# Own rows' squares summed on VectorE, and new places for four groups of transfers, in a hybrid attention layer on eight cores

## What was changed

The squares of the own and near rows are added by VectorE into wsq_sum, slice by slice, and TensorE sums them over the 128 partitions once, at the last Q step. The ring wsq has four places, wsq_sum takes the fifth. SyncE asks for key tile i + 3 at IK i, where it was i + 2, and for four at the start; the five own tiles are asked for at q7 (behind q7's own tile), where it was S4. The memory rows' pieces go to O0, O5, O10, O16; TA's groups to O38, O46, MK0 + 1 and MK0 + 7 steps, their masks six steps behind; TB to MK0 + 13 steps.

```diff
-NSQ = 5
+NSQ = 4
-AHEAD_AT = AT["S", S_EARLY - 2]
+AHEAD_AT = AT["q", S_EARLY + 1]
-PIECE_AT = [AT["O", i] for i in (2, 8, 14, 20)]
+PIECE_AT = [AT["O", i] for i in (0, 5, 10, 16)]
-TA_AT = [AT["O", i] for i in (18, 22, 26, 30)]
+TA_AT = [AT["O", 38], AT["O", 46], M0 + 1, M0 + 7]
-TB_AT = AT["O", 36]
+TB_AT = M0 + 13
...
+        wsq_sum = at("wsq_sum", [P, 384], F32, RH + 16 * KB + NSQ * 1536)
...
-                if kind == "IK" and 0 < i < KT - 2:
-                    x_tile(i + 2)
+                if kind == "IK" and 0 < i < KT - X_LEAD:
+                    x_tile(i + X_LEAD)
...
-                    for k in range(3):
+                    for k in range(X_LEAD + 1):
                         x_tile(k)
...
             def xw_square(k):
-                if k >= NSQ:
-                    act.wait_ge(s.w_used, AT["Q", k - NSQ] + 1)
-                act.activation(wsq[:, k % NSQ, :], xw_raw[:, k % NXW, :], ACT.Square).then_inc(s.wsq_done, 1)
+                if k > NSQ:
+                    act.wait_ge(s.wsq_added, k - NSQ)
+                dst = wsq_sum[:, :] if k == 0 else wsq[:, k % NSQ, :]
+                act.activation(dst, xw_raw[:, k % NXW, :], ACT.Square).then_inc(s.wsq_done, 1)
...
+            def wsq_add(k):
+                dve.wait_ge(s.wsq_done, k + 1)
+                if k >= 2:
+                    dve.wait_ge(s.wsq_added, k - 1)
+                dve.tensor_tensor(wsq_sum[:, :], wsq_sum[:, :], wsq[:, k % NSQ, :], ALU.add).then_inc(s.wsq_added, 1)
...
                 if kind == "Q" and i + NW - 1 < KT:
                     xw_low(i + NW - 1)
                 if kind in ("Q", "IK"):
                     split(n)
+                if kind == "Q" and i + NW - 1 < KT:
+                    wsq_add(i + NW - 1)
...
-                pe.wait_ge(s.wsq_done, k + 1)
-                if k == 0:
+                if k == KT - 1:
+                    pe.wait_ge(s.wsq_added, KT - 1)
                     pe.wait_ge(s.ident_ready, 2)
-                for b in range(3):
-                    last = pe.matmul(bank[5][:, b:b + 1], wsq[:, k % NSQ, P * b:P * b + P], ones[:, 0:1], start=start and b == 0, stop=stop and b == 2)
+                    for b in range(3):
+                        last = pe.matmul(bank[5][:, b:b + 1], wsq_sum[:, P * b:P * b + P], ones[:, 0:1], start=True, stop=True)
```

More of the change, by code:

```diff
@@ L264, in __init__ @@
         self.wsq_done = sem("wsq_done")
+        self.wsq_added = sem("wsq_added")
         self.wms_done = sem("wms_done")
@@ L1224, in _ @@
                 low(k)
+                if k > 0:
+                    wsq_add(k)
             for n, (kind, i) in enumerate(PLAN):
@@ L1513, in first_projections @@
                 for c, rows in enumerate(groups):
-                    three([bank[2 + c][:, 0:256]], *rows, [hi], [lo], start, stop)
-                pe.wait_ge(s.wsq_done, k + 1)
-                if k == 0:
+                    last = three([bank[2 + c][:, 0:256]], *rows, [hi], [lo], start, stop)
+                if k == KT - 1:
+                    pe.wait_ge(s.wsq_added, KT - 1)
                     pe.wait_ge(s.ident_ready, 2)
-                for b in range(3):
-                    last = pe.matmul(bank[5][:, b:b + 1], wsq[:, k % NSQ, P * b:P * b + P], ones[:, 0:1], start=start and b == 0, stop=stop and b == 2)
+                    for b in range(3):
+                        last = pe.matmul(bank[5][:, b:b + 1], wsq_sum[:, P * b:P * b + P], ones[:, 0:1], start=True, stop=True)
                 return last
```

## The computation

```
hn   = rms_norm(x, g_norm);  proj = hn @ w_in
A = sliding-window attention (16 heads, 2 key heads, window of two chunks back, sinks, T5 bias)
B = sparse attention: indexer scores -> top 256 keys per row -> attention over those (4 heads, T5 bias)
C = cross attention into rms_norm(mem, g_mem) @ w_mem_kv (4 heads)
y = concat[A, B, C] * silu(gate);  out = rms_norm(x + y @ w_out, g_final)
rms_norm(v, g) = v * rsqrt(mean(v*v) + eps) * g
```

## Baseline

| what | us |
|---|---|
| three runs: median (lowest to highest) | 478.68 (474.37 to 491.04) |
| the profiled execution | 475.93 |
| its span on the slowest core, core 1 | 474.1 |
| spans of the eight cores | 462.5 to 474.1 |
| TensorE busy, core 1 | 443.2 (93%) |
| VectorE busy | 324.7 (68%) |
| ScalarE busy | 284.6 (60%) |
| GpSimd busy | 88.7 (19%) |
| moved by the DMA engines | 106.08 MB, mean 224 GB/s |

### Its profile

One profiled execution on the slowest core, in us unless ns is written; L12 is line 12 of the kernel. 1 busy time (PEld: TensorE's weight loads), 2 busy tenths in 40 slices (PEclk: granted clock), 3 DMA queues, 4 the chain that ended last, 5 costly groups with the idle time before them and its releaser, 6 DMA issues. The chain is left out here.

```text
span 474.1 us, 7164 instructions; the slowest of 8 cores (462.5 to 474.1 us)
## 1 busy us (share of the span) xinstructions
PE 443.2 (93%) x2626; PEld 387.2 (82%) x2626; DVE 324.7 (68%) x641; ACT 284.6 (60%) x439; POOL 88.7 (19%) x44
## 2 busy tenths in 40 slices
PE   5999989968999999899899899999997999999992
PEld 5898969957788888688687689989886899999971
DVE  2776799923449875479799997765696954434485
ACT  5887798723435564559757956565568844433363
POOL 0000000000004776765577100000400000000000
PEclk8999988876778888778899999999998999999998
DMA  8999369855937899999778874454574799642842
GB/s 207 318 321 323 121 186 242 256 195 104 185 127 237 259 279 267 267 272 312 250 228 299 307 237 169 156 179 126 167 267 150 233 255 388 237 159 90 324 164 89
DMA packets 39493, 106.08 MB, mean 224 GB/s; under 512 B 5090, under 2 KB 14578, under 8 KB 39458
## 3 DMA queue, kind: packets, MB, share of 16 engines
q1 hardware_dynamic: 38258, 102.92, 70.0%
q10 hardware_dynamic: 1200, 2.70, 1.9%
HBM read 103.85 MB, written 3.39 MB: 226 GB/s over the span
## 5 line engine op out<-in xcount | busy, mean ns | idle before, releaser
L790 ACT ACTIVATE w_hi<-w_raw 128x1024 fp32r<-128x1024 f32 (+1 forms) x136 | 143.0, 1059 | 97.4 <-PE bank L1479 56.9
L1103 DVE TENSOR_TENSOR w_lo<-w_raw,w_hi 128x1024 fp32r<-128x1024 f32 (+1 forms) x104 | 133.0, 1284 | 88.7 <-ACT w_hi L790 88.4
L730 POOL TENSOR_TENSOR w_lo<-w_raw,w_hi 128x1024 fp32r<-128x1024 f32 x32 | 76.7, 2408 | 179.8 <-DVE w_lo L1103 159.5
L1475 PE MATMUL bank<-w_hi,own_hi 128*128 128x512 f32 (+1 forms) x160 | 57.7, 411 | 8.1 <-DVE w_lo L1103 4.5
L1479 PE MATMUL bank<-w_hi,own_lo 128*128 128x512 f32 (+1 forms) x160 | 55.0, 395 | 0.0
L1477 PE MATMUL bank<-w_lo,own_hi 128*128 128x512 f32 (+1 forms) x160 | 54.8, 393 | 0.0
L1475 PEld LDWEIGHTS bank<-w_hi,own_hi 128*128 128x128 f32 x160 | 31.3, 206 | 17.4 <-POOL w_lo L730 6.5
L1475 PE MATMUL bank<-q_hi,hn_hi 128*128 128x256 f32 (+2 forms) x128 | 43.4, 339 | 0.0
L1477 PE MATMUL bank<-q_lo,hn_hi 128*128 128x256 f32 (+2 forms) x128 | 41.0, 321 | 0.0
L1479 PE MATMUL bank<-q_hi,hn_lo 128*128 128x256 f32 (+2 forms) x128 | 41.0, 320 | 0.0
L1156 DVE TENSOR_SCALAR_CACHE_REDUCE count_junk<-W,cand 128x1024 bf16<-128x1024 f32 x31 | 39.5, 1273 | 0.5
(11 more groups left out here) (260 smaller groups left out, 940.5 us busy)
## 6 DMA issues: line engine op xcount, KB each, us to landing
w_raw<-w_stream SPq DMA_DIRECT2D x105, 512.0 KB, 5.1
w_raw<-w_stream SPq DMA_DIRECT2D x16, 514.0 KB, 7.6
x_raw<-x_turned SPq DMA_DIRECT2D x16, 512.0 KB, 5.3
w_raw<-x_rows SPq DMA_DIRECT2D x16, 512.0 KB, 5.9
wk_raw<-w_stream SPq DMA_DIRECT2D x16, 256.0 KB, 6.0
xw_raw<-x_near_turned SPq DMA_DIRECT2D x16, 192.0 KB, 6.6
xn_raw<-mem_rows ACTq DMA_DIRECT2D x4, 512.0 KB, 6.8
memT_raw<-mem_turned SPq DMA_DIRECT2D x16, 128.0 KB, 3.0
```

What stands on the lines that cost most here:

```text
L730: pool.tensor_tensor(w_lo[:, ring_of(t), 0:w], raw_of(t, 0, w), w_hi[:, ring_of(t), 0:w].bitcast(F32), ALU.subtract)\
L790: act.activation(w_hi[:, ring_of(t), 0:w], raw_of(t, 0, w), ACT.Copy).then_inc(s.w_high, 1)
L1103: dve.tensor_tensor(dst, raw, hi.bitcast(F32), ALU.subtract).then_inc(s.w_low_dve, 1)
L1475: pe.matmul(d, hi, r, start=start, stop=False)
```

## On the chip

The edit saved 3.3% of the run time.

| | median of the runs, us | lowest to highest |
|---|---|---|
| before | 477.46 (4 runs) | 474.37 to 491.04 |
| changed | 461.04 (4 runs) | 459.3 to 483.54 |

The ratio is 0.9665, 95% interval 0.9587 to 0.9743: by the medians the change takes 16.4 us off. The highest run of either kernel, and a fifth one of the changed kernel at 469.0 us, fell in a state in which one die runs longer at a lower clock, and are left out of the ratio. The profiled execution took 461.01 us, its slowest core, core 7, spans 459.2. TensorE is busy for 416.5 us of that (91%), VectorE for 332.4 (72%).

The account below looks back on a forecast made before the run. Mid-kernel, core 1 was held by its clock, core 3 by the late DMA, ScalarE, GpSimd, TensorE chain. Core 1 lost 2.0, 6.0, 2.0 (465.9), core 3 2.0, 8.4, 6.0 (458.1); their middle is 462 us, range 451 to 473.

Parts of the forecast that it names:

- Squares: Q steps: moving own-row square sums from TensorE to VectorE gains 2.0 us, bounds 0 and 4.
- Three chains end together: Before the own rows' root: ScalarE, VectorE and TensorE finish near 59 us, so relieving TensorE alone leaves it waiting.
- first rival: Q steps: the own-row squares give back their full 8.7 us, making 455 us; chance 0.07.
- The last key rows: Before query tile 6: reordered requests remove TensorE's wait and slow restart, 6.0 us on core 1, 8.4 on core 3.
- fifth rival: Last key rows: request order changes nothing because tile 15 waits for its slot, making 469 us; chance 0.05.
- no wait before query tile 6: Index stage, a sign of being right: TensorE's idle of 4.34 us there (core 3: 6.7) is gone.
- Own tiles ten us later: Behind query tile 7: own tiles asked for about 10 us later still land in time, the first at 103.
- fourth rival: Own tiles land behind ScalarE's turn: 499 us if four wait, 471 if one; chance 0.04 of ending slower.
- Tables late: Own rows, 160 to 225 us: moving TA and TB later gains 2 us on core 1, 6 on core 3.
- second rival: Middle of the own rows gives nothing, as own tiles fill the engines or GpSimd's pass binds: 466 us; chance 0.16.
- Memory pieces: Own rows: memory rows start two to four tiles earlier but stay in that stage; no separate gain was credited.
- third rival: 80 to 235 us: TensorE without pauses gets the low clock on every core, 466 up to 470 us; chance 0.12.

Follow-up runs that it names:

- third set: Last four follow-up kernels, run on one chip beside the kernel before (472.72 us, 11 runs): the changed kernel as it is and with one part taken back at a time.
- g3: Changed kernel with the squares summed on TensorE at every Q step as before: 466.40 us, ratio 0.9842 to the kernel before.
- g2: The changed kernel itself, run again for comparison on one chip: 461.36 us, ratio 0.9757 to the kernel before.
- f4: Kernel before with only the five own tiles' requests moved to q7: 467.48 us, ratio 0.9852.
- f5: Kernel before with only the key tiles asked for one step earlier: 470.67 us, ratio 0.9888.
- g1: Changed kernel with the key tiles' requests as before, own tiles still at q7: 461.63 us, ratio 0.9764 to the kernel before.
- e1: Kernel before with only the squares summed on VectorE: 472.04 us, ratio 0.9879.
- e4: Kernel before with only the memory rows' pieces asked for earlier: 477.09 us, ratio 1.0001.
- f2: Changed kernel with each query tile asked for one place earlier: 460.57 us, ratio 0.9726 to the kernel before.
- g4: Changed kernel with TA and TB loaded early as before: 466.08 us, ratio 0.986 to the kernel before.
- e3: Kernel before with only TA and TB loaded late: 476.83 us, ratio 0.9932.
- second set: Middle four follow-up kernels, run on another chip beside the kernel before (473.22 us, 7 runs): request-order parts alone, and two further edits of the changed kernel.

## Looking back

### Why the prediction was right, and where a term missed

**The time.** 462.0 was forecast, 461.04 measured; the third set has 461.36. That it is so close is in part luck. The sum was the middle between core 1 (465.9) and core 3 (458.1). In the profiled execution these two came out, with the 1.8 us outside the span, near 455.5 and 449.7, some 8 to 10 us below, and the time was set by core 7, for which no term was worked out. The gain over the kernel before is less certain than the time after: 16.4 us in the result, 11.4 in the third set, because the kernel before took 477.46 and 472.72. And the parts don't match as well as the sum.

**Squares: the mis-sized term.** The step said 2.0 us, bounds 0 and 4; measured were 5.8 alone (interval 2.9 to 8.7) and 5.0 on top of the rest (4.0 by the ratios). Its local figures held nearly: a Q step of 2.26 us for 2.4, an add of 0.47 from start to start for 0.5, VectorE as the new bound, the idle time of 5.1 us shortly behind the last Q step. What failed was the count of steps in which TensorE paced the others. The prediction took the distance from tile 7 at 26.78 to tile 15 at 47.64 in one execution, in which the inputs had run late and ScalarE was still catching up at 2.06 us a step until 34 us; eight steps of 2.4 against that gave 1.7. In the profiled execution of the changed kernel it came out near that: the root is at 57.7 in the mean, 59.3 before, so 1.6 us. But of the seven profiled kernels with the squares on TensorE that of before has the earliest root (59.3 to 61.0, mean 60.4), and of the six with VectorE's adds and the root in its old place the changed kernel has the latest (56.2 to 57.7, mean 56.7); by the means the root moved 3.7 us. In g3 the inputs were in time (core 6 makes no catch-up step at 2.06 from 22 us on), and from there to g2 the root moved 4.7 us (60.8 to 56.1). "Three chains end together" was read as three independent ones. Two of them were held by TensorE, as the brackets at 46.55 ("PE bank L1519") said. The first rival (the full 8.7) doesn't hold either: TensorE arrives 8.5 us earlier (60.5 to 52.0), waits some 5 for bq (5.1 on core 1 of g2), and the stage ends 4.4 earlier.

**The last key rows: right by themselves, open in the whole.** 6.0 and 8.4 us were forecast for cores 1 and 3; f4 measured 7.0 (interval 4.2 to 9.8), with the index stage at 45.2 us for 54.2 in the profile of before, 9.0 shorter. The wait for q_lo is gone. The fifth rival (order does nothing) falls with f4 and f5. The step credited the pair of edits; f4, f5 and g1 show that either one does most of it and the earlier key tiles add nothing to the moved own tiles. In the changed kernel the stage itself is long again (52.6 us), because TensorE comes earlier and waits there for bq, and the third set leaves 1.7 us for the order, so it is not shown that its 7 us stand inside the sum. The step that charged 1.7 us for a slow restart of TensorE behind the old wait charged nothing for one behind the new wait of 5 us that it foresaw; the clock of 0.50 from 58 to 64 us is that restart, though it costs little (0.3 us by e1 and e4). The earlier key tiles were costed at nothing, 1 to 2 us if uncovered; they cost 1.0 us of the index stage (g2 against g1), and it does not show in the medians. The sign "no wait before query tile 6" held from the fourth query tile on; the two before it waited 2.0 us together for their own landing on core 7.

**Own tiles ten us later: right that it is covered**, the first is there at 102.36, so the fourth rival is refuted. Query tile 8 and the builds behind them were given some 15 us to spare. That was too much: tb_dram's build holds SyncE for 15.16 us, and query tile 9 behind it comes 3.8 us late on core 7, the core that sets the time. Asking sooner for the query tiles (f2) gained nothing.

**Tables late: right in direction and about in size.** 2 and 6 us were forecast by core, 3.2 alone and 4.7 with the rest measured. The sign given for it, an own rows stage shorter by 5 us on core 3 and by 2 on core 1, was far exceeded in the profiles (14.5 and 13.3 us, and 0.5 on core 7), and the tables can't account for that: g4 against g2 gives 4.1 in the mean. On core 1 part is the clock (0.80 before in the middle, 1.00 after); the rest stays open. The chain was the one named: fewer waits of ScalarE for w_raw, so of TensorE for GpSimd's w_lo. The second rival falls with g4. That the memory stage has room on the queues held for the stage but not for its first steps, where the tables cost about 0.6 us through cq. The stage to the end is 192.6 us instead of 191.8, 0.6 over the upper end of what was said. That g4 is worth more than e3 (4.7 to 3.2) lies within the intervals; that a TensorE with fewer pauses leaves less cover would fit, and so would the higher clock (0.94 in the third set, 0.91 in e3), by the prediction's own split between cores 1 and 3. Neither was shown. No mask on TA waits for its load on any core.

**Memory pieces: right**, nothing (1.0001).

**Clock.** The third rival, the low clock on all cores, did not come: 0.973 to 0.984. For its price (4 to 8 us) there is only a comparison between chips: the kernel before took 477.99 us where nearly all its cores ran at 0.91, and 473.22 where they ran at 0.97, so 4.8 us. But the change doesn't bring it. e1, e3 and e4 had about 0.91 on every core of their profiles, and so had the kernel before in their set; it had 0.97 in the second set and 0.93 to 0.97 in the third, which has the chip number of the first. So neither the kernel nor the chip alone decides it, and what does stays open. Part of the fall on cores 0 and 1 in the view of all cores (core 1: 474.1 to 453.7) may be the clock's, which is why the ratios within a set and not the profiles carry the sizes above.

### What to carry to other kernels

When an engine's work is to be taken away and others seem to end at the same time, look at the releaser in the brackets of those others: if it is the engine itself, through a buffer, they are no chains of their own and will follow it until their own work per step is the bound. Count the steps so held in an execution in which the inputs are in time, not in one that is catching up. Large loads asked for early for a later stage can make a small, urgent one late in the same queue; asking for them some ten us later cost nothing here and gave 7 us by itself. Gains measured alone don't add: two edits that cure one wait don't, and here the parts alone come to 16.0 us (5.8, 7.0 and 3.2) and the whole, in the set in which it was taken apart, to 11.4. Look at the core that will set the time, which need not be one of those that set it before.

### What the runs showed of the hardware

The low clock comes by pairs of cores. In the profile before, cores 0 and 1 had mean clocks of 0.925 and 0.913, the six others 0.967 to 0.978. In e1 core 1 falls to 0.81 at 76 us (4 us stretches, the granted clock is the third number from the end) and is there at 150 too:

```profile
72.00:76.00 4.00, 4.00 (x30) 3.83 (x29) 4.00 (x5) 3.38 (x4) 0.00 (x0) 0.88 0.81 245
76.00:80.00 4.00, 4.00 (x23) 3.56 (x22) 3.92 (x5) 4.00 (x6) 0.00 (x0) 0.81 0.90 274
150.00:154.00 4.00, 4.00 (x24) 3.65 (x23) 3.92 (x8) 2.48 (x3) 2.77 (x2) 0.81 0.86 271
```

The Trainium skill ("TensorE: Matmul & The Clock Gate", Seeing it yourself) says that a current limit takes a whole die to 13/16 of the clock when three of its cores run dense matmuls. The size agrees (0.81). The whole die agrees with e1, where all eight cores have means of 0.905 to 0.917, and not with the profile of before, where two cores of a die have it and two don't. The low clock costs less than its share: the kernel before needs 1.0% more at 0.91 than at 0.97 (477.99 and 473.22 us, two chips), where the clocks differ by 6%. That the stages in which TensorE waits for DMAs cover the rest was not tested by itself.

A float32 add of 128x384 on VectorE takes 0.55 us and lets the next instruction start after 0.47. A build of a spread table from device memory to device memory (L672) occupies SyncE's queue for 15.16 us in five transfers on core 7 (7.3 to 17.7 us over the cores of five profiles), against 2.70 us for five weight tiles of 512 KB there.

An idle time of 5.14 us took TensorE's granted clock to 0.50 on core 3 of the changed kernel, and from 58 to 64 us four of its eight cores stood at 0.50 throughout.
